# Down pieces of the experts issued by ScalarE on its own DMA queue, behind the copy of the product that frees their place

## What was changed

The down pieces 6 to 29 of each layer are issued by ScalarE on its own queue: behind its copies of the down product of expert e it issues the down piece of expert e + 3, which goes to the place that the down piece of expert e had. SyncE issues all gates and ups, and the downs 0 to 5, 30 and 31. The first pass of SyncE's loop is written out (it has the downs 0 to 5), and ScalarE's last pass is written out too. No wait stands before ScalarE's issue but the one that its copies have.

```diff
--- before.py
+++ after.py
@@ -266,6 +266,9 @@
             return 4 if e % 2 == 0 else 7
 
 
+        def down_src(l, e):
+            return p["moe_w_down"][l, bass.ds(e, 1)].rearrange("o (p c) f -> p (o c f)", c=FC)
+
         @block.sync
         def _(sp):
             def load(place, src, slot=None, lap=None):
@@ -286,19 +289,23 @@
             def up_src(w, l, e):
                 return w[l, bass.ds(e, 1)].rearrange("o (p c) f -> p (o c f)", c=KC)
 
-            def down_src(l, e):
-                return p["moe_w_down"][l, bass.ds(e, 1)].rearrange("o (p c) f -> p (o c f)", c=FC)
-
             def load_moe(l):
                 base = MOE_BASE[l]
                 load(base, up_src(p["moe_w_gate"], l, 0))
                 load(base + 1, up_src(p["moe_w_up"], l, 0))
-                with sp.Fori(0, 5) as i:
+                def step(i, k):
+
+                    at = base + 2 + 3 * k
+                    load(18 * i + at, up_src(p["moe_w_gate"], l, 6 * i + k + 1), at % RING)
+                    if isinstance(i, int):
+                        load(18 * i + at + 1, down_src(l, 6 * i + k), (at + 1) % RING)
+                    load(18 * i + at + 2, up_src(p["moe_w_up"], l, 6 * i + k + 1), (at + 2) % RING)
+
+                for k in range(6):
+                    step(0, k)
+                with sp.Fori(1, 5) as i:
                     for k in range(6):
-                        at = base + 2 + 3 * k
-                        load(18 * i + at, up_src(p["moe_w_gate"], l, 6 * i + k + 1), at % RING)
-                        load(18 * i + at + 1, down_src(l, 6 * i + k), (at + 1) % RING)
-                        load(18 * i + at + 2, up_src(p["moe_w_up"], l, 6 * i + k + 1), (at + 2) % RING)
+                        step(i, k)
                 at = base + 92
                 load(at, up_src(p["moe_w_gate"], l, EXPERTS - 1))
                 load(at + 1, down_src(l, EXPERTS - 2))
@@ -1029,16 +1036,24 @@
                 ins.then_inc(m["xg_act"], 1)
                 silu(0, both_bank(0))
 
-                def step(i, k):
+                def load_down(place, e):
+
+                    nc.scalar.dma_start(ring[place % RING][:], down_src(l, e)).then_inc(arrived[place % RING], 16)
+
+                def step(i, k, loads=True):
                     hidden_out(6 * i + k)
                     down_out(6 * i + k, k % 2)
+                    if loads:
+                        load_down(MOE_BASE[l] + 12 + 3 * k, 6 * i + (k + 3))
                     silu(6 * i + (k + 1), both_bank(k + 1))
 
                 for k in range(6):
-                    step(0, k)
-                with act.Fori(1, 5) as i:
+                    step(0, k, k >= 3)
+                with act.Fori(1, 4) as i:
                     for k in range(6):
                         step(i, k)
+                for k in range(6):
+                    step(4, k, k < 3)
                 hidden_out(EXPERTS - 2)
                 down_out(EXPERTS - 2, 0)
                 silu(EXPERTS - 1, both_bank(EXPERTS - 1))
```

## The program it belongs to

```python
def diff_attention(h, w_in, ..., w_out, lambda_init, cos, sin): ...   # q,k,v = h @ w_in; chunk mask; softmax difference; @ w_out
def conformer_conv(h, w_in, b_in, dw_w, dw_b, ...): ...               # GLU, depthwise conv of width 31, LayerNorm, silu; @ w_out

def hier_moe(h, w_rg, b_rg, w_re, b_re, w_gate, w_up, w_down):
    ...                                       # group top-1 of 4, expert top-2 of its 8, weights -> combine
    for e in range(N_EXPERTS):                # 32
        hid = jax.nn.silu(t @ w_gate[e]) * (t @ w_up[e])   # (256,1024) @ (1024,512)
        y = y + combine[:, e:e + 1] * (hid @ w_down[e])    # (256,512) @ (512,1024)
    return y.reshape(B, S, D)
```

## The kernel as it stood

| | us |
|---|---|
| median of 3 runs (lowest, highest) | 1243.82 (1239.48, 1245.2) |
| the profiled execution: own time | 1245.31 |
| the profiled execution: span | 1243.6 |
| TensorE busy | 1171.5 (94%) |
| VectorE busy | 302.6 (24%) |
| ScalarE busy | 260.9 (21%) |
| chain that ended last: TensorE | 73% |
| chain that ended last: DMA | 23% |
| DMA moved | 436.57 MB, mean 351 GB/s |

### One profiled run, no edit

How to read it: one execution, slowest core, us unless ns; L and a number is a source line. 1 busy time by engine, 2 the same in 40 slices (tenths; PEclk the granted TensorE clock), 3 DMA queues, 4 the chain that set the end, 5 groups by cost and what they waited for, 6 DMA issues and landing times.

```text
span 1243.6 us, 19289 instructions
## 1 busy us (share of the span) xinstructions
PE 1171.5 (94%) x8018; PEld 666.0 (54%) x8018; DVE 302.6 (24%) x780; ACT 260.9 (21%) x609; POOL 47.5 (4%) x51
## 2 busy tenths in 40 slices
PE   6998999999999999999979999999999999998997
PEld 3444567555555544444448855755555555444443
DVE  3365343111111111111127943411111111111111
ACT  2256420111111111111123651011111111111111
POOL 0000000020000000000003800000000000000000
PEclk9999989999999999999999998999999999999999
DMA  9893116999999999999999233499999999999995
GB/s 333 270 351 127 67 69 236 419 405 428 426 427 430 429 426 429 428 429 430 428 394 371 107 136 136 143 418 427 428 427 427 429 427 428 429 428 429 429 427 212
DMA packets 54306, 436.57 MB, mean 351 GB/s; under 512 B 16240, under 2 KB 16592, under 8 KB 29680
## 3 DMA queue, kind: packets, MB, share of 16 engines
q1 hardware_dynamic: 53584, 435.15, 84.5%
q0 software_dynamic: 672, 0.71, 0.2%
HBM read 434.79 MB, written 1.05 MB: 350 GB/s over the span
## 4 chain that ended last, share of the span: by engine, by line
PE 73%; DMA 23%; ACT 2%; DVE 1%; issue 1%; SPq 0%; ACTq 0%; DVEq 0%
PE psum L665 27%; DMA ring<-in_moe_w_up 19%; PE psum L696 12%; PE psum L707 7%; PE psum L466 6%; PE psum L545 5%; DMA ring<-in_moe_w_down 3%; PE psum L652 2%; PE psum L486 2%; PE psum L590 2%; PE psum L675 2%; PE psum L619 1%; PE psum L376 1%; DMA ring<-in_diff_w_in 1%; PE psum L393 1%
## 5 line engine op out<-in xcount | busy, mean ns | idle before, releaser
L665 PE MATMUL psum<-ring,scratch 128*64 128x256 f32 x4096 | 477.0, 381 | 23.9 <-DMA ring<-in_moe_w_gate 14.4
L665 PEld LDWEIGHTS psum<-ring,scratch 128*64 128x64 f32 x4096 | 285.1, 137 | 196.4 <-issue 54.0
L696 PE MATMUL psum<-ring,scratch 128*64 128x512 f32 x1024 | 231.3, 593 | 9.5 <-DMA ring<-in_moe_w_down 9.0
L1430 DVE TENSOR_TENSOR scratch<-scratch,psum 128x256 f32<-128x256 f32 x64 | 38.4, 600 | 535.0 <-ACT scratch L1010 535.0
L696 PEld LDWEIGHTS psum<-ring,scratch 128*64 128x64 f32 x1024 | 73.1, 137 | 131.2 <-issue 123.4
L1021 ACT ACTIVATE scratch<-psum 64x512 f32<-64x512 f32 x128 | 75.6, 591 | 316.6 <-PE psum L696 315.0
L707 PE MATMUL psum<-scratch,router_w 128*128 128x512 f32 x256 | 118.4, 605 | 2.8 <-ACT scratch L1021 2.8
L466 PE MATMUL psum<-ring,hT 128*128 128x512 f32 x192 | 86.7, 603 | 0.8 <-DMA ring<-in_diff_w_in 0.8
L1014 ACT ACTIVATE scratch<-psum 128x256 f32<-128x256 f32 x64 | 24.5, 383 | 267.1 <-PE psum L675 267.1
L707 PEld LDWEIGHTS psum<-scratch,router_w 128*128 128x128 f32 x256 | 46.0, 189 | 61.9 <-issue 61.9
L1010 ACT ACTIVATE scratch<-psum 128x256 f32<-128x256 f32 x64 | 24.5, 383 | 185.3 <-PE psum L665 185.3
(11 more groups left out here) (186 smaller groups left out, 651.1 us busy)
## 6 DMA issues: line engine op xcount, KB each, us to landing
ring<-in_moe_w_gate SPq DMA_DIRECT2D x64, 2048.0 KB, 26.9
ring<-in_moe_w_up SPq DMA_DIRECT2D x64, 2048.0 KB, 28.9
ring<-in_moe_w_down SPq DMA_DIRECT2D x64, 2048.0 KB, 29.4
ring<-in_diff_w_in SPq DMA_DIRECT2D x6, 2048.0 KB, 19.6
ring<-in_conv_w_in SPq DMA_DIRECT2D x4, 2048.0 KB, 31.9
ring<-in_diff_w_out SPq DMA_DIRECT2D x2, 2048.0 KB, 16.4
ring<-in_conv_w_out SPq DMA_DIRECT2D x2, 2048.0 KB, 21.0
x<-in_x SPq DMA_DIRECT2D x2, 512.0 KB, 4.5
```

The source lines that it names most:

```text
L665: mm = pe.matmul(psum[hf * SLOTS:(hf + 1) * SLOTS, bank, col:col + 256], rows_in[:, c, :], w[:, c, hf * 256:(hf + 1) * 256], start=(c == 0 ...
L696: mm = pe.matmul(psum[hf * SLOTS:(hf + 1) * SLOTS, 5, :], moe["hidT"][:, f, :], w[:, f, hf * 512:(hf + 1) * 512], start=(f == 0), stop=(f ...
L1430: V.tensor_tensor(moe["hid"].rearrange("q c k -> q k c"), moe["silu"].rearrange("q (k c) -> q k c", c=FC), psum[:, bank, 256:512].rearrang ...
```

## A guess before measuring

Transfers were taken to bound both expert stages. The terms summed to 0 for both layers, plus 0 to 1 us for gaps where the backlog is thin: 1244 us, range 1236 to 1253.

## On the chip

The kernel now needs 1.1% more time.

The changed kernel takes 1256.28 us (median; 1253.14 to 1258.79) against 1244.39 us for the kernel before, measured beside it: a ratio of 1.0111, 95% interval [1.0081, 1.0141]. It is slower by 12 us, 1.1%. The profiled execution has a span of 1257.1 us against 1243.6 us.

A forecast was written before the change was run, and what follows sets the result against it.

The forecast's parts named there:

- The bound: In both expert stages, transfers set the end: 16 DMA engines fully busy at 426 to 429 GB/s, 14.7 us an expert.
- The later issue costs no transfer time: Moved downs issue about 1.3 us later, behind ScalarE's copies; five or more gate and up pieces stay queued: 0 us.
- Downs land sooner and gates and ups later: In the expert stages, if two queues share the engines, downs land sooner, gates and ups up to 4.9 us later.
- The last down product stays where it is because the last landing does: At the second stage's end, same total transferred before the last pieces, so the last down product starts near 1228.87 us.
- The other side named by the prediction: Two interleaved streams lower the engines' rate by 1.5% over 2 x 400 us, adding 12 us: 1256 us; slower 0.20.

## Afterwards

### Why the prediction was wrong

The prediction was 1244 us, no change; the measured median is 1256.28 us, against 1244.39 us before.

**The main cause.** The kernel became slower by 12 us because the down pieces on ScalarE's queue overtake the gate and up pieces that SyncE had queued before them. They land 13.9 us after their issue instead of 37.1 us. Near the end of an expert stage two down pieces have then landed ahead of an up piece that TensorE needs first, and it comes two pieces later for that. When the last six moved downs of each layer went back into SyncE's order, and the other 18 stayed on ScalarE's queue, the kernel took 1237.87 us (ratio 0.9976 [0.9951, 1.0]). When only these six were moved, it took 1252.22 us (ratio 1.0082 [1.005, 1.0114]).

**How it costs time although no transfer is slower.** The order of use is gate, down, up. In order, pieces land about when TensorE comes to them, and behind the last landing little work is left. When downs land first, the same bytes are through at the same time, but the gates and ups are later. Up 28 of the second stage landed 49.3 us ahead of the stage's last landing before the change (1178.8 to 1228.1) and 39.1 us ahead of it after (1195.8 to 1234.9). That is 10.2 us, two pieces of 4.9 us. TensorE waited 1.1 us for it, with down 28 landed at 1178.8 us and down 29 at 1195.4 us, neither of them usable yet. From there it was 46.5 us to the last down product without a wait for a transfer, and the transfers had only 39.1 us to go. The difference of 7.4 us is the new tail; it was 0.8 us. Both stages have it, 7.0 and 6.6 us more than before. The sum of 13.6 us is the growth of the span in the profiled executions (13.5 us), as the other differences between them cancel.

**The bound: right.** The prediction held that the transfers fill the 16 engines in both stages at about 428 GB/s. The changed kernel shows 428 GB/s too, and from the last down ahead of the moved ones to the last landing 379.5 and 377.6 us against 380.4 and 378.4 us.

**The later issue costs no transfer time: right.** With the downs on SyncE's queue but issued behind ScalarE's copies, the kernel took 1243.39 us (ratio 0.9995 [0.9965, 1.0024]). With ScalarE issuing them ahead of its copies it still took 1253.54 us (1.0094 [1.0065, 1.0124]). A delay of a whole expert is another matter: there the transfers fell to 396 GB/s for 50 us, a loss of about 3.6 us.

**Downs land sooner and gates and ups later: right in kind, too small in size.** The prediction said that gates and ups would land up to 4.9 us later, one piece. At the end of a stage it was 10.2 us, two pieces, since two downs were ahead of their turn.

**The last down product stays where it is because the last landing does: the step that failed.** The last landing did stay, within each stage. The prediction then took the distance from it to the last product as given. It had said that TensorE would run out of pieces some experts earlier, and it did (from 350 to 450 us it was busy for 91.61 us instead of 100). But it had not followed what becomes of the work of the landed downs: that TensorE can't do it while it waits for a gate or up ahead of it in its own order. It comes behind the stall, and the last stall then ends with more work in front than there are transfers left. This term was put at 0 us and measured 13.6 us for both stages.

**The other side named by the prediction: right in sign, wrong in mechanism.** It gave 1256 us for a lower rate of two interleaved streams. The time came out there, but the rate did not fall (428 GB/s), so the agreement is chance.

**How the two queues share the engines.** A single down piece beside a queue of gates and ups lands in 13.9 us, where its 2.1 MB alone take 4.9 us at 428 GB/s and the pieces of the one long queue took 35 to 38 us. In the trace's packets, from 3 to 12 us after the issue of down 28 of the second stage, ScalarE's queue started 126 packets of 16 KB and SyncE's 109. The Trainium skill, DMA: Bandwidth & Descriptors, section Queues, rings and completion order, states that each DMA engine goes in turn through the queue rows that have work, a packet at a time. In these 9 us the trace agrees. The same page, section Issuing engines are not separate DMA queues, says that issuing from several engines saves only the sequencer's time of issue. For the rate the trace agrees (428 GB/s either way); the order of landings did change here, and with it the time by 12 us.

**What stays open.** Giving back the last six downs measured 0.24% below the kernel before, at an interval whose end is 1.0; whether overtaking in mid-stage gains anything is not settled, also because TensorE's granted clock differs from one execution to the next. Moving the issue to ScalarE without overtaking any transfer wasn't tried on its own.

### What to carry to other kernels

When a stage is bound by transfers, their order is as much a part of the schedule as their rate: a transfer on a second queue overtakes the first queue's backlog, and every piece that lands ahead of its turn puts one that is needed sooner back by its own length. Count at the last stall of the consumer: its remaining work against the transfer time that remains; here the larger one set the end (46.5 us of work against 39.1 us of transfers). Early landings in the middle of a long stage can be made good while the transfers are slower than the work, and those near its end can't: here 18 moved downs cost nothing, and the last six, within two laps of the ring of nine, cost what all 24 did.

### What the runs showed of the hardware

Two queues with work share the engines without loss of rate (428 GB/s with one and with two), and a piece alone on its queue lands in 13.9 us beside a long backlog on the other. In the run with only the last six downs moved, TensorE's clock fell to the lower of its two levels (1.2 GHz) for 3.4 and 6.8 us, at waits of 3.1 and 5.4 us. The down products behind these waits took 5.35 and 5.81 us instead of 3.65 us.

The granted clock adds some noise to profiled spans. With the last six downs back in order it was at full (2.4 GHz) in the whole stretch ahead of the first expert stage, from 155 to 200 us. The kernel before had 0.89 on average there, with 10.2 us at the lower level. So the span of that run, 1233.2 us, is not compared, and its median is. The two rows, that run first:

```profile
155.00:200.00 45.00, 41.89 (x290) 30.71 (x290) 24.09 (x80) 8.22 (x20) 0.00 (x0) 1.00 0.38 140
```

```profile
155.00:200.00 45.00, 42.38 (x232) 30.11 (x231) 22.95 (x78) 8.95 (x21) 0.00 (x0) 0.89 0.24 89
```
